# Router to first expert unit: rows normalised once and split in place, gathers and positions ahead of the choice's weights

## What was changed

ScalarE now writes the normalised rows once in f32 in the k-blocked order (x1n, two operations) and then copies them, without reordering, to the reduced format x1hi (two more). x1n has the address of x1lo, and VectorE makes x1lo in place as x1n minus x1hi. VectorE no longer makes the low part of block 0 ahead of the router's choice; it makes both blocks after the first pick. ScalarE drains x1T2 ahead of the last squares and x1T3 ahead of the root, and the load of g_final is issued after the exponentials. The weights of the choice (weights) come after the positions, the first gathers, the ranking and the order, instead of before the positions. The first gathers write banks 4 to 7 and no longer wait for gb3. turn_table and put_in_places move from between the gathers into the second part of unit 0; the products for the order and the token counts become put_in_order, ahead of unit 0. The warming products of TensorE go from 8 to 10 before pos, and 3 are added after counts.

```diff
@@ -316,6 +316,7 @@
     e.at += 8192
     fifth = place("fifth", [P, 2, KD * CH], F32, fifth_at)
     x1hi = e("x1hi", [P, M, D], F32R)
+    x1n = place("x1n", [P, M, D], F32, e.at)
     x1lo = e("x1lo", [P, M, D], F32R)
     gfbc = e("gfbc", [P, D])
     xgT = [e(f"xgT{n}", [P, KD, 2 * P]) for n in range(2)]
@@ -412,6 +413,7 @@
         unit_exp = sem("unit_exp")
         unit_probs = sem("unit_probs")
         diag_ready = sem("diag_ready")
+        rows_turned = sem("rows_turned")
         hi_ready = sem("hi_ready")
         lo_ready = sem("lo_ready")
         shift_ready = sem("shift_ready")
@@ -427,6 +429,7 @@
         gate_first = sem("gate_first")
         table_turned = sem("table_turned")
         places_ready = sem("places_ready")
+        order_done = sem("order_done")
         placed_done = sem("placed_done")
         order_ready = sem("order_ready")
         pick_ready = sem("pick_ready")
@@ -552,7 +555,7 @@
         def gathered(k, first=False):
-            return bank[k // 2 + k % 2 * 4][:, 0:256] if first and k < 4 else bank[k // 2 % 2][:, k % 2 * 256:(k % 2 + 1) * 256]
+            return bank[4 + k][:, 0:256] if first and k < 4 else bank[k // 2 % 2][:, k % 2 * 256:(k % 2 + 1) * 256]
         def head_slot(h):
@@ -975,22 +978,24 @@
                 x1_turned(1)
                 step.settle()
                 step.do(act.activation(tiny[:, 16:17], ident[:, 0:1], ACT.Sqrt))
+                x1_turned(2)
                 x1_squares(3)
-                x1_turned(2)
+                x1_turned(3)
                 root(3, tiny[:, 4:4 + M])
-                x1_turned(3)
-
-                act.dma_start(gfbc[:, :], g_final.partition_broadcast(P)).then_inc(gf_in, 16)
                 drained(act, "out3")
                 act.wait_ge(rms_ready, 3)
                 for m in range(M):
-                    act.activation(by_blocks(x1hi, m), by_rows(x1, m), ACT.Copy, scale=tiny[:, 4 + m:5 + m]).then_inc(hi_ready, 1)
+                    act.activation(by_blocks(x1n, m), by_rows(x1, m), ACT.Copy, scale=tiny[:, 4 + m:5 + m]).then_inc(rows_turned, 1)
+                for m in range(M):
+                    act.wait_ge(rows_turned, m + 1)
+                    act.activation(x1hi[:, m, :], x1n[:, m, :], ACT.Copy).then_inc(hi_ready, 1)
                 for n in range(2):
                     copy_out(f"gb{n + 2}", gt2bc[:, n * 512:n * 512 + 512], bank_of(f"gb{n + 2}")[:, :])
                 act.wait_ge(rt_shift, 1)
                 act.activation(r4[:, 1, :, :], r4[:, 0, :, :], ACT.Exp).then_inc(rt_exp, 1)
                 act.wait_ge(rt_shift, 2)
                 act.activation(r1[:, 6, :], r1[:, 5, :], ACT.Exp).then_inc(rt_exp, 1)
+                act.dma_start(gfbc[:, :], g_final.partition_broadcast(P)).then_inc(gf_in, 16)
                 def xg_out(d, pb, r, first=False):
@@ -1454,10 +1459,8 @@
                 def low_rows(m):
                     dve.wait_ge(hi_ready, m + 1)
-                    dve.scalar_tensor_tensor(by_blocks(x1lo, m), by_rows(x1, m), tiny[:, 4 + m:5 + m], by_blocks(x1hi, m).bitcast(F32),
-                                             ALU.mult, ALU.subtract).then_inc(lo_ready, 1)
-
-                low_rows(0)
+                    dve.tensor_tensor(x1lo[:, m, :], x1n[:, m, :], x1hi[:, m, :].bitcast(F32), ALU.subtract).then_inc(lo_ready, 1)
+
                 drained(dve, "rsh")
                 for m in range(M):
                     made(dve, f"rt{m}")
@@ -1503,25 +1506,6 @@
                 dve.tensor_tensor(sel[:, :, :].rearrange("p m (g n) -> p m g n", g=EXPERT_GROUPS), four,
                                   r8[:, 6].unsqueeze(2).to_broadcast([P, M, EXPERT_GROUPS, PER_GROUP]), ALU.mult).then_inc(sel_ready, 1)
-                dve.wait_ge(rt_exp, 2)
-                do(dve.tensor_reduce(r1[:, 3, :], r4[:, 1], AX, ALU.add))
-
-                do(dve.tensor_scalar(r1[:, 7, :], r1[:, 6, :], 1.0, 2.0, ALU.add, ALU.mult))
-                settle()
-                do(dve.tensor_tensor(r1[:, 8, :], r1[:, 3, :], r1[:, 7, :], ALU.mult))
-                settle()
-                do(dve.reciprocal(r1[:, 8, :], r1[:, 8, :]))
-                settle()
-                do(dve.tensor_tensor(r1[:, 9, :], r1[:, 8, :], r1[:, 6, :], ALU.mult))
-                settle()
-                do(dve.tensor_tensor(r8[:, 4], r8[:, 1], bc(r1[:, 8, :], PER_GROUP), ALU.mult))
-                do(dve.tensor_tensor(r8[:, 5], r8[:, 3], bc(r1[:, 9, :], PER_GROUP), ALU.mult))
-                settle()
-                do(dve.tensor_tensor(r8[:, 4], r8[:, 4], r8[:, 5], ALU.add))
-                settle()
-                dve.tensor_tensor(comb.rearrange("p m (g n) -> p m g n", g=EXPERT_GROUPS), four,
-                                  r8[:, 4].unsqueeze(2).to_broadcast([P, M, EXPERT_GROUPS, PER_GROUP]), ALU.mult).then_inc(comb_ready, 1)
-
                 made(dve, "pos")
                 dve.wait_ge(sel_ready, 1)
                 drain_done(dve.scalar_tensor_tensor(slot, bank_of("pos")[:, 0:2 * E].rearrange("p (m n) -> p m n", m=M),
@@ -1529,6 +1513,27 @@
                 drained(dve, "pos")
+                def weights():
+
+                    dve.wait_ge(rt_exp, 2)
+                    do(dve.tensor_reduce(r1[:, 3, :], r4[:, 1], AX, ALU.add))
+
+                    do(dve.tensor_scalar(r1[:, 7, :], r1[:, 6, :], 1.0, 2.0, ALU.add, ALU.mult))
+                    settle()
+                    do(dve.tensor_tensor(r1[:, 8, :], r1[:, 3, :], r1[:, 7, :], ALU.mult))
+                    settle()
+                    do(dve.reciprocal(r1[:, 8, :], r1[:, 8, :]))
+                    settle()
+                    do(dve.tensor_tensor(r1[:, 9, :], r1[:, 8, :], r1[:, 6, :], ALU.mult))
+                    settle()
+                    do(dve.tensor_tensor(r8[:, 4], r8[:, 1], bc(r1[:, 8, :], PER_GROUP), ALU.mult))
+                    do(dve.tensor_tensor(r8[:, 5], r8[:, 3], bc(r1[:, 9, :], PER_GROUP), ALU.mult))
+                    settle()
+                    do(dve.tensor_tensor(r8[:, 4], r8[:, 4], r8[:, 5], ALU.add))
+                    settle()
+                    dve.tensor_tensor(comb.rearrange("p m (g n) -> p m g n", g=EXPERT_GROUPS), four,
+                                      r8[:, 4].unsqueeze(2).to_broadcast([P, M, EXPERT_GROUPS, PER_GROUP]), ALU.mult).then_inc(comb_ready, 1)
+
                 def picks(d, r, source):
                     first, _, width = MOE[2 * d]
@@ -1544,8 +1549,13 @@
                     slots = iota_slot[:, 0:width].unsqueeze(1).unsqueeze(1).to_broadcast([P, M, n, width])
                     dve.tensor_tensor(columns(pick[buf]), slots, of_places(0), ALU.is_equal).then_inc(pick_ready, 1)
                     if source is table:
-                        low_rows(1)
+                        for m in range(M):
+                            low_rows(m)
+                        xg_out(0, 0, 0, first=True)
                         ranking()
+                        xg_out(0, 1, 0)
+                        ranked()
+                        weights()
                         dve.wait_ge(comb_ready, 1)
                     dve.wait_ge(pick_ready, r * BLOCKS + d + 1)
                     dve.tensor_tensor(columns(pickw[buf]), columns(pick[buf]).bitcast(F32), of_places(1), ALU.mult).then_inc(pickw_ready, 1)
@@ -1568,13 +1578,18 @@
                     do(dve.tensor_tensor(key_col[0:2 * E, 3:4], key_col[0:2 * E, 2:3], rank_col[0:2 * E, 3:4], ALU.add))
                     settle()
                     dve.tensor_scalar(places[0:2 * E, :], place_row[0:2 * E, :], key_col[0:2 * E, 3:4], None, ALU.is_equal).then_inc(places_ready, 1)
+
+                def table_moved():
+
                     dve.wait_ge(table_turned, 1)
                     dve.tensor_copy(tableT[0:2 * E, :], bank[6][0:2 * E, 0:M * P]).then_inc(places_ready, 1)
-
-                def ranked():
-
                     dve.wait_ge(placed_done, 1)
                     do(dve.tensor_copy(placed[:, :, :, :], bank[7][:, 0:4 * E].rearrange("p (m j n) -> p m j n", m=M, j=2)))
+                    settle()
+
+                def ranked():
+
+                    dve.wait_ge(order_done, 1)
                     dve.tensor_copy(order[0:E, :], bank[7][0:E, 4 * E:5 * E]).then_inc(order_ready, 1)
                     do(dve.tensor_copy(needs[:, 0:WIDE_PLACES], bank[7][:, 5 * E:5 * E + WIDE_PLACES]))
                     do(dve.tensor_scalar(needs[:, WIDE_PLACES:], bank[7][:, 5 * E + WIDE_PLACES:6 * E], float(WIDE // NARROW), None, ALU.mult))
@@ -1614,10 +1629,10 @@
                             dve.tensor_copy(half_row(x1, m, half), final_bank(m, half)[:, :]).then_inc(kept, 1)
                         dve.wait_ge(kept, 4 * r)
                         picks(0, r, placed)
-                    xg_out(0, 0, r, first=not late)
-                    if not late:
-                        ranked()
-                    xg_out(0, 1, r)
+                        xg_out(0, 0, r)
+                        xg_out(0, 1, r)
+                    else:
```

(28 more changed lines are left out.)

## The computation

```python
h = rms_norm(x, g_norm2) * (1.0 + sc2) + sh2
x = x + gt2 * hier_moe(h, ...)
return rms_norm(x, g_final)

def hier_moe(h, ...):
    lg = hf @ w_router_group + b_router_group              # 4 groups
    pg = softmax(lg); gsel = argmax(lg)
    le = (hf @ w_router_expert + b_router_expert)          # 4 x 8 experts
    le_g = take(le.reshape(B * S, 4, 8), gsel)
    top_p, top_i = top_k(softmax(le_g), 2)
    wts = top_p / sum(top_p) * pg[gsel]
    comb = sum(one_hot(gsel * 8 + top_i, 32) * wts)        # 256 x 32
    for e in range(32):                                    # D_EXPERT = 256
        ye = (silu(hf @ w_expert_gate[e]) * (hf @ w_expert_up[e])) @ w_expert_down[e]
        out = out + comb[:, e:e + 1] * ye
```

## Where the time went without the edit

| what | us |
|---|---|
| runs of the kernel (3) | 529.88, 532.33, 533.48 |
| median | 532.33 |
| profiled execution, its time | 530.62 |
| profiled execution, its span | 528.9 |
| TensorE matmul busy | 437.7 (83%) |
| VectorE busy | 237.5 (45%) |
| ScalarE busy | 164.7 (31%) |

### Profiler output for the unedited kernel

How to read it: one execution, slowest core, us unless ns; L and a number is a source line. 1 busy time by engine, 2 the same in 40 slices (tenths; PEclk the granted TensorE clock), 3 DMA queues, 4 the chain that set the end, 5 groups by cost and what they waited for, 6 DMA issues and landing times.

```text
span 528.9 us, 8650 instructions
## 1 busy us (share of the span) xinstructions
PE 437.7 (83%) x3443; PEld 306.3 (58%) x3443; DVE 237.5 (45%) x611; ACT 164.7 (31%) x314; POOL 110.1 (21%) x100
## 2 busy tenths in 40 slices
PE   1749999999999978699999899999594865568683
PEld 0329999887889655689997655554241231313221
DVE  1350280437647665857556745555432131323023
ACT  4044434562755356343436121121110000100013
POOL 3008998443352003600520000000000000000000
PEclk9879999999999999599997899999887788879897
DMA  7989965525648787904799399999999999998982
GB/s 284 412 228 347 326 201 160 175 88 191 265 156 322 254 321 259 362 1 160 317 398 378 141 348 372 372 391 419 420 423 423 420 424 421 424 421 333 426 321 84
DMA packets 53791, 161.14 MB, mean 305 GB/s; under 512 B 5769, under 2 KB 31474, under 8 KB 41714
## 3 DMA queue, kind: packets, MB, share of 16 engines
q1 hardware_dynamic: 53040, 159.44, 79.1%
q10 hardware_dynamic: 642, 1.08, 0.6%
q0 software_dynamic: 64, 0.02, 0.0%
HBM read 159.47 MB, written 1.05 MB: 304 GB/s over the span
## 4 chain that ended last, share of the span: by engine, by line
PE 60%; DMA 21%; DVE 8%; SPq 4%; ACT 3%; issue 2%; ACTq 0%; DVEq 0%
PE bank L1751 22%; PE bank L2124 14%; DMA ring<-in_w_expert_up_dram 6%; PE bank L2012 4%; DMA ring<-in_w_ada_dram 4%; DMA fifth<-in_w_expert_up_dram 4%; DMA extra<-in_w_expert_up_dram 4%; DMA ring<-in_w_expert_down_dram 3%; PE bank L2141 3%; PE bank L1722 2%; PE bank L2090 2%; DVE probs L1297 1%; PE bank L1851 1%; SPq L630 1%; PE bank L2171 1%
## 5 line engine op out<-in xcount | busy, mean ns | idle before, releaser
L524 POOL TENSOR_TENSOR ring_lo<-ring,whi 128x512 fp32r<-128x512 f32 x76 | 101.1, 1365 | 156.2 <-ACT whi L795 156.1
L2124 PE MATMUL bank<-ring,xgT 128*32 128x512 f32 (+2 forms) x352 | 80.9, 652 | 24.2 <-DMA ring<-in_w_expert_up_dram 10.7
L2124 PEld LDWEIGHTS bank<-ring,xgT 128*32 128x32 f32 (+1 forms) x352 | 26.0, 130 | 77.7 <-issue 75.5
L2124 PE MATMUL bank<-extra,xgT 128*32 128x512 f32 (+2 forms) x112 | 51.4, 622 | 0.0
L2141 PE MATMUL bank<-ring,aT 128*32 128x512 f32 (+1 forms) x88 | 34.9, 666 | 18.5 <-DMA more<-in_w_expert_down_dram 17.5
L795 ACT ACTIVATE whi<-ring 128x2048 fp32r<-128x2048 f32 (+1 forms) x25 | 46.3, 1861 | 5.7 <-DMA ring<-in_w_in_dram 5.5
L1751 PE MATMUL bank<-whi,hThi 128*128 128x256 f32 (+1 forms) x144 | 41.8, 290 | 5.5 <-DVE ring_lo L1172 5.5
L1628 DVE SCALAR_TENSOR_TENSOR thg<-thg,bank 128x256 f32<-128x256 f32 x10 | 4.2, 421 | 88.7 <-ACT thg L1016 88.7
L1751 PE MATMUL bank<-ring_lo,hThi 128*128 128x256 f32 (+1 forms) x144 | 41.6, 289 | 0.0
L1751 PE MATMUL bank<-whi,hTlo 128*128 128x256 f32 (+1 forms) x144 | 41.6, 289 | 0.0
L2124 PE MATMUL bank<-fifth,xgT 128*32 128x512 f32 (+1 forms) x80 | 40.6, 666 | 0.0
(11 more groups left out here) (364 smaller groups left out, 1024.5 us busy)
## 6 DMA issues: line engine op xcount, KB each, us to landing
ring<-in_w_ada_dram SPq DMA_DIRECT2D x24, 1024.0 KB, 9.0
ring<-in_w_expert_gate_dram SPq DMA_DIRECT2D x21, 1024.0 KB, 10.7
ring<-in_w_expert_up_dram SPq DMA_DIRECT2D x21, 1024.0 KB, 12.4
ring<-in_w_in_dram SPq DMA_DIRECT2D x16, 1024.0 KB, 9.2
more<-in_w_expert_down_dram SPq DMA_DIRECT2D x14, 1024.0 KB, 15.8
ring<-in_w_expert_down_dram SPq DMA_DIRECT2D x9, 1024.0 KB, 15.8
extra<-in_w_expert_down_dram SPq DMA_DIRECT2D x7, 1024.0 KB, 13.1
extra<-in_w_expert_gate_dram SPq DMA_DIRECT2D x6, 1024.0 KB, 9.8
```

The costliest lines, as they stand in the source:

```text
L524: ins = eng.tensor_tensor(lo[:, w], chunk(kind, n)[:, w], hi[:, w].bitcast(F32), ALU.subtract)
L2124: ins = pe.matmul(bank[2 + pb][rows_of, part.start * FF:part.stop * FF], xgT[d % 2][:, k, pb * P + j * width:pb * P + (j + 1) * width], pa ...
```

## Timing with the edit

Run time went down by 0.69%.

The changed kernel took 528.33 us (median of 20 runs), the kernel before 531.59 us (median of 20 runs). The ratio is 0.9931, with a 95% interval from 0.9913 to 0.9949: by the ratio 3.7 us less (2.7 to 4.6 by its interval), by the two medians 3.3.

What follows compares the result with a forecast made beforehand. The prediction took the start of unit 0 (299.65 us) to bound the kernel, with TensorE busy behind it. Its terms, 2.5 + 0.7 - 0.3 + 1.8 - 0.8 = 3.9 us gained, gave 528.0 us, likely 524.8 to 531.8.

Steps and rivals of the forecast that it cites:

- the 1% that was held likeliest: Whole kernel: a time within 1% of the kernel before, chance 0.57; faster by over 1% 0.36, slower 0.07.
- The shift passes through: From unit 0 on: TensorE is busy for the next 70 us, so an earlier unit 0 shifts nearly everything behind it.
- The start of the choice: Ahead of the router's choice: low part of block 0 gone, router's last products earlier; start 284.7 to 282.2, 2.5 us gained.
- Positions ahead of the weights, 0.7 us: Behind the selection: positions were used at 290.97, after the weights, though TensorE had them a little earlier; 0.7 us gained.
- its way to a slower kernel: Warming products end after the selection, weights come late for the table in unit 0, TensorE stalls, clock falls: 533.5 us.
- Both low parts behind the pick, 0.3 us lost: Behind the pick: two contiguous operations of about 1.15 us each against one strided block of 1.97; 0.3 us lost.
- The table's products, 1.8 us out of the gathers and 0.8 back: Between the gathers: table's turn, placing (0.58 us) and a wait leave, about 1.8 us; some 0.8 returns inside unit 0.
- up to 2 us more: Unit 0, 8.04 us partly at a low clock: up to 2 us more gain if TensorE stays warm, not counted.

## Looking back

### Why the time was forecast rightly, and which steps were not

The forecast was 528.0 us with a range of 524.8 to 531.8; the changed kernel took 528.33 us, 0.69% less than before, within the 1% that was held likeliest. The sum was 3.9 us, counted from 532.33 us, the median of three runs. The gain was 4.47 us in the traces, up to the end of the first expert unit, 3.7 by the ratio and 3.3 by the medians, from 531.59 us, the median of twenty. The terms were less good than the sum, and that it came so near is in part luck: 2.3 us too much for the table's products and the order of the positions stand against 1.3 too little for the start of the choice and 1.75 of clock that was not in the sum.

**The main cause.** The kernel is faster because the router's choice starts 3.80 us sooner: 3.98 us behind the first VectorE operation on the mixer's last output chunk, from which all starts here are counted, instead of 7.78. Two waits were in front of it, VectorE's low part of block 0 (1.99 us) and TensorE's last router products (3.42 us, now 2.32, and begun 1.08 us sooner). Either one holds most of the gain back. With VectorE's low part put back ahead of the choice, and the rows split by the old reordering operations, the kernel took 531.36 us and unit 0, the first expert unit, ended 3.41 us later. With only ScalarE's two copies of the transposed rows put back behind the last squares and the root of the norm, it took 530.42 us and unit 0 ended 2.81 us later. These two do not add up, 6.2 us against a whole gain of 4.47 in the traces: the selection, which ends the choice, started at 12.42 us with both waits, at 12.15 with the low part alone, at 11.06 with the late copies alone and at 8.80 with neither. The early start is needed but is not enough. In two kernels that kept it the gain was lost behind the selection: with the reordering operations behind the pick 532.82 us, with the weights ahead of the positions 531.83.

**The shift passes through: right.** The forecast said that an earlier unit 0 shifts everything behind it. The stretch from its end to the end of the span was 221.2 us before and 221.5 after. Over all eight traces it was 221.1 to 224.4, so this is shown to a few us only.

**The start of the choice: right in kind, too small.** It was put at 2.5 us and measured 3.80. The products not only start sooner, they also ran faster: twenty in 2.32 us at a granted clock of 0.99, for 3.42 at 0.68. With the old order of copies, TensorE waited 0.91 us ahead of them and they took 3.50 us again, at 0.66.

**Positions ahead of the weights, 0.7 us: this step failed.** It measured 0.03. TensorE had the selection at 286.88 but was still at its warming products (products whose result nobody reads, there to keep it busy) until 287.87. The forecast knew this stall, but only as the first half of its way to a slower kernel, and not in its sum. With 4 warming products in place of 10, the step from selection to positions shrank by 0.66 us and the granted clock stayed at 1.00, so the six products more were pure cost there. The move of the weights is still needed, for a reason that the forecast did not have: ScalarE now makes four row operations instead of two, and the exponentials that the weights wait for end 11.7 us behind the last chunk, where the selection is out at 9.0. With the weights put ahead of the positions again, unit 0 ended 3.33 us later and the kernel took 531.83 us.

**Both low parts behind the pick, 0.3 us lost: right,** 0.31. Two operations in order took 2.28 us, and with the reordering ones in the same place 3.85. The Trainium skill, in "Vector Engine (DVE) Microarchitecture Reference", section 5.2, gives for another operation 1.054 ns per column for contiguous streams and 1.71 to 2.51 where elements hop one by one. The trace agrees, with about 1.11 ns (2.28 us for 2048 columns) and 1.88 ns (3.85 us).

**The table's products, 1.8 us out of the gathers and 0.8 back: this step failed, and the clock hid it.** Start and length of unit 0 together gave 1.36 - 0.25 = 1.11 us, close to the 1.0 forecast, but they are other things. Only 0.58 us of table work left that stretch; no wait went with it. Inside unit 0 the table costs 1.23 us: with its products there unit 0 took 8.29 us, and with them ahead of it 7.06, at the price of 0.80 ahead. Of two kernels with the weights ahead of the positions, the one with the table's products ahead of unit 0 too ended unit 0 0.39 us sooner. What filled the hole was TensorE's clock, which the forecast left out of its sum and named only as up to 2 us more: 0.77 us in the gathers and 0.98 us in unit 0 (8.04 against 7.06 for the same products at the full clock), 1.75 together. Before, the granted clock was 0.53 from 298.0 to 301.3 us; after, it was 1.00 through all of unit 0. The Trainium skill, in "TensorE: Matmul & The Clock Gate", Part 1, says that "the default state is throttled, and activity releases the throttle". The traces agree in direction: with the reordering operations behind the pick, where TensorE was busy for 1.85 of 4 us ahead of its last gathers, the granted clock fell to 0.53 and they took 1.2 us longer. Which of the parts (shorter waits, three added warming products after the counts, no wait for the drain of gt2's last bank ahead of the first gathers) keeps the clock up in the changed kernel was not separated.

### What to carry to other kernels

When two waits end close to each other in front of a long serial chain (here 1.4 us apart, the router's products at 283.35 us and the low part at 284.77), taking away one shows little, 0.27 or 1.36 us here against 3.62 for both: list everything that its first instruction waits for, with the end of each, and move them together. Before moving work into a stretch where an engine is "free", see whether that engine's own queue (warming products, a table load) has something in front; a filler that ends after the data is ready is a wait. And count from a common event inside the traces: the part ahead of this change moved by up to 3.7 us (275.35 to 279.07) between executions of kernels that are the same there, nearly as much as the whole gain.

### What the runs showed of the hardware

Short waits of TensorE cost more than themselves. With the weights ahead of the positions, TensorE idled 2.3 us and the first sixteen gather products then ran from 291.24 to 294.56 us at a granted clock of 0.53; they ended 1.1 us behind x1lo (293.45), where in the changed kernel they ended 0.56 behind it. With the rows split by the reordering operations behind the pick, 1.57 us of VectorE's time became 3.01 at the end of unit 0. The table's products in the second half of unit 0, 0.93 us in the chain of waits (0.34 + 0.59), lengthened it by 1.23 us: the thirty-two expert products around them took 3.76 us (1.88 + 1.88) against 3.46 where nothing stood between (7.06 - 3.60, if its first half took as long as the others').

The order in which elements are written costs on ScalarE as on VectorE. Its two copies of 128 x 1024 elements that reorder took 3.88 us, the two that do not 1.99. So the new split takes 1.99 us more of ScalarE and saves VectorE 1.68 (two operations of 1.99 and 1.97 us before, 2.28 together after); the changed kernel's chain of waits runs through these operations of VectorE and through none of ScalarE's row operations.
